# RWKV pairs: the decay and rate products read half the rows each and stand between two score products

## What was changed

`lo` becomes one tile: tanh of the decay's low-rank values in rows 0 to 63, the rate's in rows 64 to 127. W is a product over rows 0 to 63 and A one over rows 64 to 127, and the two zero fills on GpSimd and the wait for them go. The order is W, A, K, R, KK, V, bonus for all pairs. W and A get a gap of their own, between `grams(p, 1)` and `grams(p, 2)`; four K blocks stand behind `grams(p, 2)` (five before), five blocks (four K, one R) behind the turned scores (three K and W before), and one R block (A and two R before) between the token transposes. ScalarE takes W and A right after it loads the tanh table and squares the key when K is taken.

```diff
-R_K, R_W, R_A, R_R, R_KK, R_V, R_BONUS = range(7)
-RW_OUTS = (8, 1, 1, 8, 1, 8, 1)
+R_W, R_A, R_K, R_R, R_KK, R_V, R_BONUS = range(7)
+RW_OUTS = (1, 1, 8, 8, 1, 8, 1)
-FILL = {"start": 1, "bonus": 1, "grams": 5, "gram0": 4, "first": 3}
+FILL = {"start": 1, "bonus": 1, "low_rank": 2, "grams": 4, "gram0": 5, "first": 1}
...
-        lo = area(taken[0], 2, T2)
+        lo = area(taken[0], T2)
...
                     if j in (R_W, R_A):
-                        ins = nc.tensor.matmul(b[:, 0:T2], wl[:, q * P:(q + 1) * P], lo[:, j - R_W, :], start=True, stop=True)
+                        r = slice(64 * (j - R_W), 64 * (j - R_W) + 64)
+                        ins = nc.tensor.matmul(b[:, 0:T2], wl[r, q * P:(q + 1) * P], lo[r, :], start=True, stop=True)
...
                 grams(p, 1)
+                fill(fill_end(p, "low_rank"))
                 grams(p, 2)
                 fill(fill_end(p, "grams"))
...
-                    act.wait_ge(S("lo_zeroed"), 2)
-                    nc.scalar.activation(lo[0:64, 0, :], bank[i % 2][0:64, 0:T2], ACT.Tanh)
-                    nc.scalar.activation(lo[64:128, 1, :], bank[i % 2][64:128, 0:T2], ACT.Copy).then_inc(S("proj_taken"), 1)
+                    nc.scalar.activation(lo[0:64, :], bank[i % 2][0:64, 0:T2], ACT.Tanh)
+                    nc.scalar.activation(lo[64:128, :], bank[i % 2][64:128, 0:T2], ACT.Copy).then_inc(S("proj_taken"), 1)
...
                     take(gin[:, q % 2, 2, :], n=T2)
-                    if q == 0:
-                        square_key(q)
+                    square_key(q)
                 elif j in (R_W, R_A):
                     i = j - R_W
                     take(gin[:, q % 2, i, :], ACT.Tanh, n=T2, bias=..., scale=0.5)
-                    if j == R_W and q > 0:
-                        square_key(q)
...
                 take_until(fill_end(p, "bonus"))
                 tanh_table()
+                take_until(fill_end(p, "low_rank"))
                 split_rw(p + 1, R_V)
                 take_until(fill_end(p, "grams"))
...
-            nc.gpsimd.memset(lo[64:128, 0, :], 0.0).then_inc(S("lo_zeroed"), 1)
-            nc.gpsimd.memset(lo[0:64, 1, :], 0.0).then_inc(S("lo_zeroed"), 1)
```

More of the change, by code:

```diff
@@ L162, in outs_at @@
     q, r = divmod(n, sum(RW_OUTS))
[L163 to L169, removed]
+    return len(RW_OUTS) * q + sum(1 for i in range(len(RW_OUTS)) if sum(RW_OUTS[:i + 1]) <= r)
 def rw_at(q, j):
-    return len(RW_OUTS) * q + list(rw_order(q)).index(j)
+    return len(RW_OUTS) * q + j
 CONV_FROM = (8, 0, 16)
@@ L461, in build @@
         wl = area(taken[0], INNER)
-        lo = area(taken[0], 2, T2)
-        assert taken[0] == XG_LO
+        lo = area(taken[0], T2)
+        assert taken[0] <= XG_LO
         cs, dd, Wc, kk2, sdk, kp = [area(XG_LO + i * T2, T2) for i in range(6)]
@@ L1046, in fill @@
                     q, k = divmod(filled[0], sum(RW_OUTS))
-                    for j in rw_order(q):
+                    for j in range(len(RW_OUTS)):
                         if k < RW_OUTS[j]:
@@ L1842, in square_key @@
             def square_key(q):
-                act.wait_ge(S("proj_taken"), taken_n[0] - (q > 0))
+                act.wait_ge(S("proj_taken"), taken_n[0])
                 nc.scalar.activation(kk2, gin[:, q % 2, 2, :], ACT.Square, scale=V("rwkv_k_k_2", q)).then_inc(S("rw_kk2"), 1)
@@ L1880, in take_until @@
                     q, i = divmod(took[0], len(RW_OUTS))
-                    take_rwkv(q, rw_order(q)[i])
+                    take_rwkv(q, i)
                     took[0] += 1
@@ L2950, in _ @@
             pool.wait_ge(S("rw_zeroed"), 3)
-            pool.wait_ge(S("proj_done"), 92 + 2 * FT + DT)
-            nc.gpsimd.memset(lo[64:128, 0, :], 0.0).then_inc(S("lo_zeroed"), 1)
-            pool.wait_ge(S("lo_zeroed"), 1)
-            nc.gpsimd.memset(lo[0:64, 1, :], 0.0).then_inc(S("lo_zeroed"), 1)
-            pool.wait_ge(S("lo_zeroed"), 2)
             pool.wait_ge(S("h_tile"), 4 * DT)
@@ L2969, in gemm_sizes @@
     for p in range(PAIRS):
-        n += [DT if RW_OUTS[j] > 1 else 0 for j in rw_order(p)]
+        n += [DT if n_ > 1 else 0 for n_ in RW_OUTS]
     n += [len(m) * (k1 - k0) for m, k0, k1 in OUT_PIECES] + [2 * DT - 1, 1] + [DT] * 5 + [0, 0, 8] * 4
```

## The program it belongs to

```python
r, k, v, g, w_lo, a_lo = jnp.split(h, ...)              # w_lo and a_lo: 64 channels each
w = -jax.nn.softplus(-(w0 + jnp.tanh(w_lo) @ w2)) - 0.5 # decay, w2 is 64 x 2048
a = jax.nn.sigmoid(a0 + a_lo @ a2)                      # rate,  a2 is 64 x 2048
kk = k * k_k / norm(k * k_k)
k = k * (1 + (a - 1) * k_a)
y = _wkv7_scan(r, exp(-exp(w)), k, v, -kk, kk * a)      # done here in chunks, by score products and an inverse
y = groupnorm(y) * ln_w + ln_b + sum(r * k * r_k) * v   # the last term is the bonus
```

## Baseline

| what | value |
|---|---|
| median of three | 1555.76 us (1553.38 to 1556.97) |
| profiled execution, its own time | 1557.62 us |
| span of the profile | 1555.8 us |
| granted TensorE clock | 0.992 of full |
| PE / DVE / ACT / POOL busy | 97% / 63% / 54% / 3% |
| PE's share of the chain that ended last | 88% |
| decay and rate products, L1063 | 32 products from 705.8 to 1183.7 us |

### Its profile

How to read it: one execution, slowest core, us unless ns; L and a number is a source line. 1 busy time by engine, 2 the same in 40 slices (tenths; PEclk the granted TensorE clock), 3 DMA queues, 4 the chain that set the end, 5 groups by cost and what they waited for, 6 DMA issues and landing times.

```text
span 1555.8 us, 26754 instructions
## 1 busy us (share of the span) xinstructions
PE 1502.9 (97%) x10508; PEld 1327.2 (85%) x10508; DVE 982.4 (63%) x1881; ACT 843.3 (54%) x2045; POOL 49.1 (3%) x28
## 2 busy tenths in 40 slices
PE   7999999999999999898899999999999999999997
PEld 7599877887889999797798888988889887789986
DVE  3368386444348885687677777777777413666764
ACT  3256444445147775555666666666665414555553
POOL 1144100000000000000000000000000000000000
PEclk9999999999999999999999999999999999999999
DMA  9364232212445555322111101111011125333331
GB/s 374 115 227 163 92 108 87 77 55 82 135 161 179 179 187 190 108 96 95 55 55 55 52 32 55 55 56 51 32 56 55 54 89 206 126 109 122 123 121 43
DMA packets 25820, 167.79 MB, mean 108 GB/s; under 512 B 3680, under 2 KB 5088, under 8 KB 6112
## 3 DMA queue, kind: packets, MB, share of 16 engines
q1 hardware_dynamic: 24512, 164.97, 29.9%
q10 hardware_dynamic: 1184, 1.11, 0.2%
HBM read 165.03 MB, written 1.05 MB: 107 GB/s over the span
## 4 chain that ended last, share of the span: by engine, by line
PE 88%; ACT 5%; DVE 4%; issue 2%; DMA 1%; SPq 0%; DVEq 0%; ACTq 0%
PE bank L747 8%; PE bank L748 8%; PE bank L749 8%; PE bank L731 5%; PE bank L1089 4%; PE bank L1072 4%; PE bank L877 3%; PE bank L823 3%; PE bank L1239 3%; PE bank L1223 3%; PE bank L1102 3%; PE bank L1074 2%; PE bank L1073 2%; PE bank L761 2%; PE bank L1216 1%
## 5 line engine op out<-in xcount | busy, mean ns | idle before, releaser
L660 DVE TENSOR_TENSOR ring_lo<-ring,w_hi_rw 128x1024 fp32r<-128x1024 f32 x117 | 142.6, 1221 | 39.0 <-ACT w_hi_rw L1503 37.8
L1503 ACT ACTIVATE w_hi_rw<-ring 128x1024 fp32r<-128x1024 f32 x117 | 122.6, 1051 | 52.3 <-PE bank L749 31.3
L660 DVE TENSOR_TENSOR w_lo<-ring,w_hi 128x1024 fp32r<-128x1024 f32 x80 | 98.3, 1232 | 76.2 <-ACT w_hi L1503 75.3
L1072 PE MATMUL bank<-x_hi,w_hi_rw 128*128 128x272 f32 x384 | 135.4, 352 | 0.1
L1471 ACT ACTIVATE arena<-bank 128x272 f32<-128x272 f32 (+2 forms) x165 | 66.8, 406 | 125.4 <-PE bank L749 37.8
L1503 ACT ACTIVATE w_hi<-ring 128x1024 fp32r<-128x1024 f32 x98 | 103.2, 1056 | 21.0 <-PE bank L749 15.0
L1074 PE MATMUL bank<-x_hi,ring_lo 128*128 128x272 f32 x384 | 110.9, 289 | 0.0
L1073 PE MATMUL bank<-x_lo,w_hi_rw 128*128 128x272 f32 x384 | 110.9, 289 | 0.0
L747 PE MATMUL bank<-u_hi,w_hi 128*128 128x256 f32 x320 | 90.8, 284 | 1.4 <-DVE w_lo L660 1.4
L748 PE MATMUL bank<-u_lo,w_hi 128*128 128x256 f32 x320 | 90.5, 283 | 0.0
L749 PE MATMUL bank<-u_hi,w_lo 128*128 128x256 f32 x320 | 90.5, 283 | 0.0
(11 more groups left out here) (488 smaller groups left out, 4304.7 us busy)
## 6 DMA issues: line engine op xcount, KB each, us to landing
ring<-wstream SPq DMA_DIRECT2D x151, 1024.0 KB, 4.9
con<-consts SPq DMA_DIRECT2D x1, 2400.0 KB, 15.2
h<-xT SPq DMA_DIRECT2D x1, 1024.0 KB, 6.2
arena<-wlora ACTq DMA_DIRECT2D x1, 1024.0 KB, 4.6
out<-arena SPq DMA_DIRECT2D x4, 256.0 KB, 2.5
arena<-decays SPq DMA_DIRECT2D x2, 384.0 KB, 5.6
gain_post<-gains SPq DMA_DIRECT2D x1, 512.0 KB, 5.7
arena<-decays SPq DMA_DIRECT2D x1, 256.0 KB, 5.7
```

Of the source, the lines that this page charges most:

```text
L660: ops.tensor_tensor(lo, whole, hi.bitcast(F32), ALU.subtract).then_inc(S(signal), 1)
L1072: nc.tensor.matmul(b[:, 0:T2], w_hi, x_hi[:, x, k, :], start=k == 0, stop=False)
L1503: nc.scalar.activation(hi, whole, ACT.Copy).then_inc(S("w_hi_ready"), 1)
```

## On the chip

The kernel needs nearly the same time, 0.16% less.

The changed kernel takes 1552.74 us (median; 1551.24 to 1555.37) against 1555.78 us (1552.27 to 1558.7) before: ratio 0.9984, 95% interval 0.9978 to 0.9990, so 1.6 to 3.4 us faster. The forecast was 1547 us, 1541.5 to 1552.5: the right side, a third of the size, and 0.2 us outside the range. The profiled execution took 1554.18 us with a span of 1552.4 us.

A forecast was written before the change was run, and what follows sets the result against it. The prediction took TensorE to bound the pairs; -6.8 (W and A overlapping) - 5 (A's wait gone) + 1.5 (K block's wait) + 1.5 (transposes' wait) gave about -9 us, 1547 us, range 1541.5 to 1552.5.

The forecast's parts named there:

- TensorE bounds the pairs: In the pairs TensorE is busy almost without a gap, VectorE and ScalarE wait; shortening its queue shortens the time.
- W and A side by side save 0.45 us a pair: Amid the scores, products on opposite row halves overlap: about 0.45 us instead of 0.90, 6.8 us over 15 pairs.
- A's wait for ScalarE to take K goes, 5 us: W and A use banks that V and the bonus left, so A's 5.1 us wait over 15 pairs goes.
- The first K block waits for ScalarE to take W, 0 to 0.2 us a pair, put at 1.5 us: First K block needs W's bank, taken only after the table load, near 919.1: 0 to 0.2 us a pair.
- The transposes of the last chunk may wait about 0.1 us a pair, 1.5 us: Token transposes of the last chunk may still wait for ScalarE's copies: about 0.1 us a pair, 1.5 us.
- The way to slower that was named: Table load about 1 us later in most pairs stalls K's first block fifteen times: 1560 us; chance of slower 0.05.

## Review

### Why the forecast was too large: the token transposes wait for ScalarE

The forecast was about 9 us less; the medians differ by 3.0 us (1555.78 to 1552.74). The main cause of the small gain is a new wait of 0.48 us in each of 15 pairs, 7.2 us in all, in which TensorE stands before the transposes of the last token chunk until ScalarE has copied the first tokens. With only the square of the key moved out of ScalarE's queue ahead of that copy the kernel took 1545.06 us instead of 1552.74; with the take of K moved too, 1545.78 us. With a projection block shifted from behind the turned scores to between the transposes it stayed at 1552.60 us.

Point by point:

- **TensorE bounds the pairs.** Only in part. TensorE's busy time fell by 8.6 us and the time by 3 us. From the start of the turned scores to the last transposes TensorE's own queue now takes 3.88 us, but a chain through ScalarE and VectorE takes 4.36 us, and that chain binds. The stretch behind, 23.2 us to the next pair, is the same in every kernel.
- **W and A side by side save 0.45 us a pair.** Right. They hold TensorE for 0.46 us together. Over full rows in the same place the kernel took 1564.17 us, 11.4 us more, since full-row products amid half-row scores also add two changes of row count, which cost 0.41 us a pair together. The Trainium skill (TensorEngine Tiling (Array Packing), Key Properties) states that different tiles can load and multiply in parallel, and that changing the tiling mode, not just the tile, drains TensorE. The trace agrees: 0.46 us for both products, and a pause of 0.33 to 0.36 us in the weight loads at each change of row count.
- **A's wait for ScalarE to take K goes, 5 us.** Right that it goes, and somewhat too large: the 5.1 us before were a wait of the weight loads. From the first to the last transposes TensorE took 2.26 us before. With the square moved, so that the new wait is gone too, it took 1.13 to 1.14 us without A, its wait and one R block of 0.38 us, so A and its wait had cost it 0.74 us; less 0.45 for A that is 0.29 us a pair, 4.4 us.
- **The first K block waits for ScalarE to take W, 0 to 0.2 us a pair, put at 1.5 us.** Right: the weight loads stand 0.45 us at that place against 0.33 us before, so about 0.12 us a pair, 1.8 us.
- **The transposes of the last chunk may wait about 0.1 us a pair, 1.5 us.** This term failed. It is 0.48 us a pair, 7.2 us. Before, ScalarE's queue ran from the turned scores over the pack, K's take, W's take and the square of K to the token copies, and TensorE had A, its wait and two R blocks between the transposes to cover it. Counted from the start of the turned scores, TensorE's own queue up to the last transposes fell from 4.70 to 3.88 us, by 0.82. The end of ScalarE's first token copies fell only from 4.52 to 4.31 us, by 0.21: W's take left the queue, but the square stayed, and as it now stands right behind the take of K, for whose end it waits, it starts 0.40 us after that take's start, where W's take had started 0.27 us after it. The copies ended 0.18 us ahead of the last transposes before and 0.05 us ahead now, so 0.13 us was to spare. 0.82 - 0.21 - 0.13 = 0.48 us of TensorE's 0.82 is lost. The forecast counted TensorE's savings in full and did not lay the two queues side by side from their common start.

With that one term put right the sum is -6.8 - 5 + 1.5 + 7.2 = -3.1 us. That this meets the -3.0 us between the medians is in part luck: in the traces the fifteen pairs gained only 2.1 us (the first scores of the first and of the last pair are 487.12 us apart before and 485.05 us after) of the 3.4 us between the two spans, and the other 1.3 us lie outside the pairs, most of them in a stretch that is told of below. With all terms as measured the pairs come to -6.8 - 4.4 + 1.8 + 7.2 = -2.2 us, against those 2.1 us. How the 3.0 us between the medians divides is not shown, as only one execution of each kernel has a trace.

The way to slower that was named, a table load that comes later in most pairs, did not occur: the pairs from the third to the fifteenth repeat within 0.12 us.

### What to carry to other kernels

When work leaves the queue of the busiest engine, lay out from the last common event what each other engine still has to do before the next hand-over, and compare the two lengths: the gain ends where the second queue is the longer one. Here one operation of 0.43 us on ScalarE (the square), which could wait until a later stage, stood ahead of a copy on which a bank depended; moving it was worth more than twice the change itself (7.7 us against 3.0). Products over half the rows were worth more than their own saving between others of the same kind: 0.73 us a pair, of which 0.45 is the products and the rest the changes of row count that fall away.

### What the runs showed of the hardware

A stretch that the change does not touch differs between the traces. Behind the mixer TensorE stands for 2.8 us until ScalarE hands on the normalized rows, and then runs 16 fp32 products (32 instructions, L1285 before, L1282 after); the program is the same there in all kernels. The granted clock there, before the change (window, length, then PE, PEld, DVE, ACT, POOL busy, PEclk):

```profile
1303.00:1306.00 3.00, 3.00 (x7) 2.30 (x8) 2.79 (x5) 3.00 (x10) 0.00 (x0) 0.50 0.97 401
1306.00:1309.00 3.00, 3.00 (x8) 2.24 (x8) 1.32 (x4) 3.00 (x10) 1.81 (x1) 0.54 0.00 0
1309.00:1312.00 3.00, 3.00 (x15) 2.49 (x14) 2.72 (x9) 3.00 (x8) 0.00 (x0) 1.00 0.00 0
```

After it:

```profile
1300.60:1303.60 3.00, 3.00 (x9) 2.38 (x10) 2.77 (x5) 3.00 (x9) 0.00 (x0) 0.67 1.01 418
1303.60:1306.60 3.00, 3.00 (x11) 2.37 (x11) 1.32 (x3) 3.00 (x10) 1.80 (x1) 0.76 0.02 5
```

And with only the square moved:

```profile
1292.00:1295.00 3.00, 3.00 (x13) 2.53 (x14) 2.76 (x5) 3.00 (x9) 0.00 (x0) 1.00 1.00 415
```

After the same wait TensorE had 1.2 GHz (0.50) for nearly 6 us in one trace, for part of them in the second, and 2.4 GHz (1.00) at once in the third. From the first to the last of these 32 instructions it took 12.4, 11.1 and 9.5 us: up to 2.9 us between profiles, of the size of the change's own gain. The spans differ ahead of the pairs too: the first scores of the first pair start 720.98 us into the span before, 720.75 after, and 717.92 with W and A over full rows. Which clock a given execution gets, and what moves the part ahead, was not tested; so the pairs' own stretches, which repeat within 0.12 us, are the better measure of such a change than one span.
